# Statistics of a second token group's first norm: ones-matmuls on transposed tiles, or VectorE statistics of a token-major copy

### Which function is being tuned?

```
def rmsnorm(x, g):
    return x * lax.rsqrt(jnp.mean(x * x, axis=-1, keepdims=True) + EPS) * g

mod = c @ w_ada + b_ada
sh1, sc1, gt1, sh2, sc2, gt2 = split(mod, 6)
h = rmsnorm(x, g_pre_mix) * (1.0 + sc1) + sh1            # the "first norm"
proj = h @ w_in
u_pool, u_x, u_b, u_c, z_a, z_b = split(proj)
y_a = group_matmul(causal_multiscale_pool(u_pool), w_pool) * pool_scale
y_b = (u_b * causal_dwconv(u_c * u_x, conv_w, conv_b)) @ w_bout
merged = sigmoid(z_a) * y_a + sigmoid(z_b) * y_b
x = x + gt1 * rmsnorm(merged @ w_o, g_post_mix)          # second norm
h = rmsnorm(x, g_pre_ffn) * (1.0 + sc2) + sh2            # third norm
up = causal_dwconv(h @ w_up, ffn_conv_w, ffn_conv_b)
gate, val = split(up)
ff = (gelu(gate) * val) @ w_down
x = x + gt2 * rmsnorm(ff, g_post_ffn)                    # fourth norm
```

### Which lines change?

The means of squares of group 1's first norm no longer come from squares and ones-matmuls. The host also passes x token-major (`xrow`: partition p holds tokens 9p to 9p+8, 1024 channels each). During the merge stage of group 0, after each merge step of tile 0, VectorE takes mean and variance of one token column (`bn_stats` on two halves of 512 columns, `bn_aggr`), nine in all, from three buffers that the sync queue fills with 0.5 MB each. Mean squared plus variance gives the mean of squares; ScalarE takes the root of these 128 x 9 values; they are stored to DRAM (`rsd`) and read back as one row per tile, broadcast to all partitions. In the down projection of group 0 the ones-matmuls, ScalarE's squares and Ln/Exp of this norm are gone, and the norms of tiles 1 and 2 stand at (n, c) = (0, 6) and (1, 6) where they stood at (1, 4) and behind the last copies.

```
--- before.py
+++ after.py
@@ -30,6 +30,7 @@
 CW = 17
 EPS = 1e-6
 NSLOT = 13
+NTOK = 9
 N_CORES = 8
 CORE_TOK = 2048
 FS = 17
@@ -143,6 +144,8 @@
     tab = dram("tab", [128, 5 * CW])
     prm_d = dram("prm", [128, NPRM])
     cT = dram("cT", [128, 16])
+    xrow = dram("xrow", [128, NTOK * D])
+    rsd = nc.dram_tensor("rsd", [1, 128 * NTOK], F32, kind="Internal").ap()
     yT = nc.dram_tensor("yT", [NG, 128, NCH * NO], F32, kind="ExternalOutput").ap()
 
     tables = {}
@@ -167,6 +170,9 @@
         DER = buf("der", F32, 32)
         CTF = buf("ctf", F32, 16)
         CTB = buf("ctb", BF16, 16)
+        RST = buf("rst", F32, NTOK)
+        BNS = [buf(f"bns{s}", F32, 12) for s in range(2)]
+        BNA = buf("bna", F32, 2 * NTOK)
         ONES = buf("ones", BF16, 128)
         EPSB = buf("epsb", F32, 1)
         ZERO = buf("zero", F32, 16)
@@ -243,6 +249,8 @@
         TT = [area(TA, 2856 + 1428 * s, 357) for s in range(3)]
         RSB = [area(TA, 7140 + 1368 * s, 342) for s in range(2)]
         XST = area(SA, 32768, NCH * 357)
+
+        XTOK = [area(SA, 33312 + 4096 * s, D) for s in range(3)]
 
         UX = [area(SA, 12336 * s, NV) for s in range(2)]
         VV = [area(SA, 12336 * s + 4112, NV) for s in range(2)]
@@ -310,6 +318,9 @@
         RE, A0, A1, GE, GB = sem("r"), sem("tap2"), sem("taps"), sem("gelu"), sem("gbuf")
         FEA, FED = sem("ff_act"), sem("ff_dve")
         BM = sem("tmpb")
+        XTL = [sem(f"xtok{s}") for s in range(3)]
+        XTA = sem("xtok_mean")
+        XTS, RSL, RSQ, RSW, RBL = sem("xtok_sum"), sem("rst_ln"), sem("rst"), sem("rst_st"), [sem(f"rst_ld{n}") for n in range(NTILE)]
 
         def of_dn(*x):
             return FEA if (x[1] + x[2]) % 2 == 0 else FED
@@ -603,17 +614,11 @@
                 for c in range(3, NCH - TAILC):
                     for n in range(NTILE):
                         down(g, c, n)
-                        if (c, n) == (3, 0):
-                            ones(1, g + 1, 0)
                 for n in range(NTILE):
                     for c in range(NCH - TAILC, NCH):
                         down(g, c, n)
-                        if n == 1 and c == 4:
-                            ones(1, g + 1, 1)
                         if n >= 1 and c == 5:
                             ones(4, g, n - 1)
-                        if n == 2 and c == 6:
-                            ones(1, g + 1, 2)
 
         @block.scalar
         def _(e):
@@ -639,14 +644,17 @@
                     a.then_inc(*(HA.on(which, g, n) if c == 6 else HA.on(which, g, n, c)))
 
             def squares1(g, n):
-                if g == 0:
-                    e.wait_ge(*XF[n].at(g))
-                else:
-                    e.wait_ge(*XSL.at(n))
-                    e.wait_ge(*FULL.at("up", g - 1, NFF - 1, 1, NTILE - 1))
-                for c in range(NCH if g > 0 else 4):
-                    a = e.activation(hv(c, n, 0), xin(g, n, c), AF.Square)
+                e.wait_ge(*XF[n].at(g))
+                for c in range(4):
+                    a = e.activation(hv(c, n, 0), xs(n, c, 0), AF.Square)
                 a.then_inc(*SQA.on(1, g, n))
+
+            def roots_next():
+
+                e.wait_ge(*XTA.at("sums"))
+                e.activation(RST[:, :], RST[:, :], AF.Ln, bias=EPSB[:, 0:1]).then_inc(*RSL.on())
+                e.wait_ge(*RSL.at())
+                e.activation(RST[:, :], RST[:, :], AF.Exp, scale=-0.5).then_inc(*RSQ.on())
 
             def u_evac(g, c, n):
                 e.wait_ge(*FULL.at("p", g, c, n))
@@ -849,6 +857,8 @@
                         sig_b(g, n, 2)
                     if n == 1:
                         rs(2, g, 0, RSB[0])
+                        if g == 0:
+                            roots_next()
                     if n == 2:
                         rs(3, g, 0, RSA[0])
                         prenorm_h(2, g, 0, 16, 24)
@@ -920,28 +930,16 @@
                 for c in range(NCH - TAILC):
                     for n in range(NTILE):
                         evac4(g, c, n)
-                        if (c, n) == (2, 0):
-                            squares1(g + 1, 0)
                         if (c, n) == (3, 0):
-                            rs(1, g + 1, 0, RSA[0])
                             prenorm_h(1, g + 1, 0, 0, 0)
                 for n in range(NTILE):
                     for c in range(NCH - TAILC, NCH):
                         evac4(g, c, n)
-                        if n == 2 and c == 4:
-                            squares1(g + 1, 2)
-                        if n == 1 and c == 4:
-                            rs(1, g + 1, 1, RSA[1])
-                            prenorm_h(1, g + 1, 1, 0, 0)
+                        if n < 2 and c == 6:
+                            prenorm_h(1, g + 1, n + 1, 0, 0)
                         if n >= 1 and c == 5:
                             rs(4, g, n - 1, RSB[(n - 1) % 2])
-                        if n == 2 and c == 6:
-                            rs(1, g + 1, 2, RSA[0])
                     squares4(g, n, n - 1)
-                    if n == 0:
-                        squares1(g + 1, 1)
-                    if n == 2:
-                        prenorm_h(1, g + 1, 2, 0, 0)
 
         @block.vector
         def _(e):
@@ -973,8 +971,11 @@
             def prenorm_x(which, g, n, c, rst, acol, shcol):
                 first = 0 if which == 1 else XM
                 w = wide(n, first)
-                if c == 0:
-                    e.wait_ge(*RSY.at({1: 1, 2: 3}[which], g, n))
+                if c == 0 and which == 1:
+                    e.wait_ge(*XSL.at(n))
+                    e.wait_ge(*RBL[n].at())
+                elif c == 0:
+                    e.wait_ge(*RSY.at(3, g, n))
                 tt_free(which, g, n, c)
                 x = xin(g, n, c) if which == 1 else xs(n, c, first)
                 e.tensor_tensor(TT[c % 3][:, 0:w], x, rst[:, 0:w], ALU.mult).then_inc(*XN.on(which, g, n, c))
@@ -1065,6 +1066,24 @@
                         e.wait_ge(*MG.at("a", g, c // 2))
                     e.scalar_tensor_tensor(MRG[:, c * NM:(c + 1) * NM], U[c][:, 0:NM], prm(C_PSC + c),
                                            siga(g, c)[:, :], ALU.mult, ALU.mult).then_inc(*MG.on("a", g, c))
+
+            def token_sums(t):
+
+                e.wait_ge(*XTL[t % 3].at(t))
+                for h in range(2):
+                    m = e.bn_stats(BNS[t % 2][:, 6 * h:6 * h + 6], XTOK[t % 3][:, 512 * h:512 * h + 512])
+                m.then_inc(*XTS.on(t))
+                e.wait_ge(*XTS.at(t))
+                e.bn_aggr(BNA[:, 2 * t:2 * t + 2], BNS[t % 2][:, :]).then_inc(*XTA.on(t))
+
+            def token_squares():
+
+                e.wait_ge(*XTA.at(NTOK - 1))
+                pair = BNA[:, :].rearrange("p (t k) -> p t k", k=2)
+                mean, var = pair[:, :, 0], pair[:, :, 1]
+                e.tensor_tensor(RST[:, :], mean, mean, ALU.mult).then_inc(*XTA.on("squares"))
+                e.wait_ge(*XTA.at("squares"))
+                e.tensor_tensor(RST[:, :], RST[:, :], var, ALU.add).then_inc(*XTA.on("sums"))
 
             def merge_b(g, n, c):
                 i = n * NCH + c
@@ -1307,6 +1326,11 @@
                 for n in range(NTILE):
                     for c in range(NCH):
                         merge_b(g, n, c)
+                        if g == 0 and n == 0:
+                            token_sums(c)
+                            if c == NCH - 1:
+                                token_sums(NCH)
+                                token_squares()
                         if n == 2 and c < 2:
                             for k in range(4 * c, 4 * c + 4):
                                 prenorm_x(2, g, 0, k, RSA[0], 16, 24)
@@ -1362,9 +1386,9 @@
                 for n in range(NTILE):
                     for c in range(NCH - TAILC, NCH):
                         evac4(g, c, n)
-                        if n == 1 and c == 4:
+                        if n < 2 and c == 6:
                             for k in range(NCH):
-                                prenorm_x(1, g + 1, 1, k, RSA[1], 0, 0)
+                                prenorm_x(1, g + 1, n + 1, k, RSA[(n + 1) % 2], 0, 0)
                         if n == 1 and c == 6:
                             postnorm4(g, 0, 0, 5)
                         if n == 2 and c == 5:
@@ -1374,9 +1398,6 @@
                         postnorm4(g, 0, 5, NCH + 1)
                     if n == 2:
                         postnorm4(g, 1, 4, NCH + 1)
-                    if n == 2:
-                        for k in range(NCH):
-                            prenorm_x(1, g + 1, 2, k, RSA[0], 0, 0)
 
         @block.gpsimd
         def _(e):
@@ -1436,11 +1457,30 @@
                     e.wait_ge(*WFD.at("fold", p, 3))
                 e.dma_start(out=dr["w_fold"][p], in_=RING[slot["P", 0, p]][:, :]).then_inc(*WST[p].on(by=16))
 
+            for t in range(NTOK):
+                if t < 3:
+                    e.wait_ge(*CV.at(0, NCH - 1, 0))
+                else:
```

(28 more changed lines are left out.)

### Where does the old version spend its time?

The page is one execution under the profiler, slowest core; times in us unless marked ns, Lnnn a source line. Parts: engine busy times, 40 slices in busy tenths (PEclk is TensorE's granted clock), DMA queues, the critical chain, the costliest instruction groups (busy, mean ns, idle before and its releaser), DMA issues.

```text
span 1006.9 us, 19976 instructions; the slowest of 8 cores (1001.9 to 1006.9 us)
## 1 busy us (share of the span) xinstructions
PE 969.1 (96%) x7132; PEld 655.4 (65%) x7132; DVE 664.2 (66%) x974; ACT 535.2 (53%) x992; POOL 89.5 (9%) x175
## 2 busy tenths in 40 slices
PE   3799999999999999999999999999999999999996
PEld 3576666666666666666666666666666666666675
DVE  2578654536655998994379855453675599899347
ACT  1556322234577888882565332223558798787132
POOL 3002111100100011001010000000010100000000
PEclk9899999999999999999999999999999999999998
DMA  9989999821682865435559984340177374332204
GB/s 196 199 163 170 172 173 161 129 35 22 92 139 33 136 101 79 58 60 117 145 119 178 221 235 82 64 84 2 21 111 121 55 115 65 59 50 38 44 19 152
DMA packets 29249, 106.04 MB, mean 105 GB/s; under 512 B 3296, under 2 KB 5472, under 8 KB 27616
## 3 DMA queue, kind: packets, MB, share of 16 engines
q0 software_dynamic: 24192, 85.54, 51.5%
q1 hardware_dynamic: 4960, 19.22, 6.2%
HBM read 173.43 MB, written 10.49 MB: 183 GB/s over the span
## 4 chain that ended last, share of the span: by engine, by line
PE 89%; DMA 3%; DVE 3%; issue 3%; ACT 1%; POOL 0%; DVEq 0%; ACTq 0%; SPq 0%; POOLq 0%
PE ps L366 77%; PE ps L443 11%; DMA aX<-xT 2%; DMA aS<-xT 1%; PE ps L374 1%; PE ps L409 1%; DVE aS L1085 0%; DVE aS L993 0%; ACT aH L648 0%; DVE aG L1343 0%; DVE aS L1137 0%; ACT L677 0%; POOL ring L1395 0%; ACT aH L767 0%; ACT aH L773 0%
## 5 line engine op out<-in xcount | busy, mean ns | idle before, releaser
L366 PE MATMUL ps<-aH,ring 128*128 128x342 bf16 (+1 forms) x4416 | 656.8, 308 | 4.1 <-DVE ring L1057 2.1
L366 PEld LDWEIGHTS ps<-aH,ring 128*128 128x128 bf16 x4416 | 427.1, 97 | 219.4 <-issue 5.3
L443 PE MATMUL ps<-aG,ring 128*128 128x342 bf16 (+2 forms) x1166 | 155.1, 294 | 0.1
L443 PEld LDWEIGHTS ps<-aG,ring 128*128 128x128 bf16 x1166 | 108.5, 97 | 45.4 <-issue 0.4
L366 PE MATMUL ps<-aG,ring 128*128 128x342 bf16 x768 | 119.0, 307 | 2.5 <-ACT aS L677 1.9
L366 PEld LDWEIGHTS ps<-aG,ring 128*128 128x128 bf16 x768 | 73.9, 97 | 40.8 <-issue 3.8
L689 ACT ACTIVATE aS<-ps 128x342 f32<-128x342 f32 x156 | 62.4, 453 | 29.4 <-PE ps L366 29.1
L1281 DVE TENSOR_TENSOR aS<-ps,aS 128x342 f32<-128x342 f32 (+1 forms) x48 | 24.6, 515 | 58.4 <-PE ps L366 58.4
L677 ACT ACTIVATE aS<-ps 128x342 f32<-128x342 f32 x48 | 21.0, 457 | 68.6 <-PE ps L366 65.1
L689 ACT ACTIVATE aG<-ps 128x342 f32<-128x342 f32 x108 | 44.1, 454 | 22.4 <-PE ps L366 22.1
L1085 DVE TENSOR_TENSOR aS<-aS,aT 128x342 f32<-128x342 f32 (+1 forms) x88 | 44.2, 509 | 14.4 <-ACT aT L627 14.2
(11 more groups left out here) (94 smaller groups left out, 941.7 us busy)
## 6 DMA issues: line engine op xcount, KB each, us to landing
ring<-w_up POOLq DMA_DIRECT2D x44, 512.0 KB, 9.4
ring<-w_in POOLq DMA_DIRECT2D x40, 512.0 KB, 15.0
ring<-w_ada POOLq DMA_DIRECT2D x24, 512.0 KB, 18.5
ring<-w_down POOLq DMA_DIRECT2D x32, 352.0 KB, 5.4
yT<-aX SPq DMA_DIRECT2D x3, 1368.0 KB, 16.5
ring<-w_bout POOLq DMA_DIRECT2D x8, 512.0 KB, 6.7
ring<-w_o POOLq DMA_DIRECT2D x8, 512.0 KB, 7.3
aX<-xT POOLq DMA_DIRECT2D x2, 1368.0 KB, 30.6
```

The source lines that it names most:

```text
L366: m = e.matmul(ps[:, 0:cols], l, r, start=i == 0, stop=i == len(pairs) - 1)
L443: m = e.matmul(ps[:, 0:wide(n, XO)], wd(g, c, f), gb(f, n), start=f == 0, stop=f == NFF - 1)
```

### How fast was the old version?

| | |
|---|---|
| median of 3 runs | 1007.81 us (1007.28 to 1008.2) |
| profiled execution | 1008.43 us, span of the slowest core 1006.9 us |
| spans of the 8 cores | 1001.9 to 1006.9 us, granted TensorE clock 0.993 to 0.995 |
| TensorE busy | 969.1 us, 96% |
| VectorE busy | 664.2 us, 66% |
| ScalarE busy | 535.2 us, 53% |
| chain that ended last | TensorE 89%, DMA 3%, VectorE 3%, issue 3%, ScalarE 1% |
| DMA | 106.04 MB, mean 105 GB/s; the queue of the unconverted transfers (q1) 19.22 MB in 6.2% of 16 engines' span |

### What was predicted before the run?

The prediction took TensorE as the bound, busy for 96% of the span and 89% of the chain of waits. It summed 1007.8 - 5.9 + 3.3 to about 1005.2 us, range 1002 to 1010 us.

### Faster or slower?

Run time went up by 0.74%.

The changed kernel took 1015.99 us (median, 1015.07 to 1016.3) against 1008.0 us for the kernel before on the same chip: 8.0 us slower, ratio 1.0074 with a 95% interval of 1.0062 to 1.0087. The forecast was 1005.2 us, faster, with a range of 1002 to 1010 us.

The account below looks back on a forecast made before the run.

Parts of the forecast that it names:

- 5.9 us won in the down projection of the first group: Down projection of group 0: removed matmuls and two ended TensorE waits, less 0.8 us for VectorE, gain about 5.9 us.
- 3.3 us lost in the first merge stage: First merge stage: VectorE's lateness from nine token tiles plus their loading, about 3.3 us, all on TensorE's path.
- Loading 0.5 MB per tile adds perhaps 0.5 us: First merge stage: the token loads' own share of the predicted 3.3 us cost, perhaps 0.5 us.
- The strongest other way: First merge stage: slow token loads block VectorE, TensorE waits 9 to 10 us, about 1011 us; slower in all 0.18.
- The gain in the down projection: Down projection of group 0: matmuls removed and waits ended, less VectorE's added norms, put at about 5.9 us.
- The 24 removed matmuls: Down projection of group 0: three sums of squares of group 1 removed, 0.146 us per matmul, 3.5 us gained.
- the wait of 1.36 us behind the third tile's norm: Down projection, at 538.5 us: TensorE idle while ScalarE did the third tile's norm; the new order ends these 1.36 us.
- the wait of 1.86 us for ScalarE's squares: Down projection: TensorE idle 1.86 us for ScalarE's squares before the first removed sum; claimed to end.
- the forecast took off 0.8: Down projection: VectorE has two norms ahead of the last norm's tile 1 squares; 0.8 us subtracted from the gain.
- The step on VectorE's own work: First merge stage: about 1.5 us per token tile makes VectorE 2.5 to 3 us late at the eighth merge.

### Why was the prediction wrong?

The forecast was 1005.2 us: 5.9 us won in the down projection of the first group, 3.3 us lost in the first merge stage, where VectorE takes the statistics of nine token tiles between its merges. The kernel took 1015.99 us, 8.0 us more than before (1.0074, interval 1.0062 to 1.0087).

**The main cause: the token loads came late, and they stood ahead of the merges in VectorE's order.** In the trace of the changed kernel VectorE waits 2.42, 2.75 and 1.94 us for the first three loads, 7.1 us, and TensorE then 0.83 and 8.75 us for VectorE. With nothing changed but those three loads issued as soon as their buffers were free, the kernel took 1009.2 us, 0.9 us more than the kernel before and not 8.0. With all loads and waits but statistics of 16 columns in place of 512 it still took 1011.1 us. With every load and every statistic moved to stretches where VectorE was idle it took 1003.3 us.

**"Loading 0.5 MB per tile adds perhaps 0.5 us" was the step that failed.** The forecast gave no row for this term and did not look at the stretch in which the loads start. In its place the merge stage took 43.0 to 45.3 us with the loads against 35.1 us on seven of eight cores without them: 8 to 10 us, with the clock of TensorE that the longer wait cost. In the kernel before, the busy share of the DMA engines is 1.08 and 1.00 from 198 to 206 us, with weights at 174 to 179 GB/s, and 0.07 in the next 4 us. The change releases the loads at 192.8 us. The trace gives for the nine of them:

```profile
DMA to landing us min/median/max: 3.5/6.4/18.6
```

The third, issued within 1.1 us of the first, needed 18.6 us; the quickest, when the weights had landed, 3.5. The Trainium skill, in "DMA: Bandwidth & Descriptors", section "Queues, rings and completion order", says that each DMA engine takes turns, packet by packet, between the queues that have work for it. By that rule loads on the sync engine's queue get a share beside the weights on GpSimd's and not what is left behind them; the trace agrees: three tiles of 0.52 MB landed in the 19.7 us from 192.8 to 212.5 us, 80 GB/s, while the engines moved 217 to 236 GB/s in all from 198 to 210 us. No run left the weights out, so that it was they that slowed the loads is read from the trace; that the late loads cost the time is shown by the runs.

**The strongest other way was named, and was the one that came.** The prediction said that loads might come every 3.5 us or slower, VectorE block ahead of the merges and TensorE wait 9 to 10 us, with 1011 us. TensorE waited 9.6 us on the slowest core. The wait was right, though all slower outcomes together had been given a chance of only 0.18. As the reason it named all cores reading at once; what the trace shows is the core's own weights in the same stretch, and no run tells whether the other cores' reads add to it. The time was 5 us short, for the two reasons that follow.

**The clock was left out of the sum.** TensorE's granted clock went from 1.00 to 0.50 (2.4 to 1.2 GHz) in the 8.75 us of idle time and was still there in the 4 us after it: the 72 matmuls of the output projection took 13.41 us and not 10.62. Over the cores the merge stage is 10.5 to 12.7 us longer and idle time is 8.1 to 9.7 of it, so the clock adds 1.7 to 3.1 us. The Trainium skill, in "TensorE: Matmul & The Clock Gate", section "What's actually happening", has the engine fall to 1.2 GHz when it idles; the windows of this case agree (0.50 at 222 to 230 us). The sum of the forecast's other way held the wait alone.

**The gain in the down projection was put at 5.9 us; most cores show 4.0.** The 24 removed matmuls gave their 3.5 us, and the wait of 1.36 us behind the third tile's norm went. But the wait of 1.86 us for ScalarE's squares stood in the trace of the slowest core alone; another core had 1.11 us and six had none. And the new wait of TensorE for VectorE's squares of the fourth norm is 1.31 us, where the forecast took off 0.8. Per core the down projection went from 82.6 to 80.2 us and the stretch behind it from 389.2 to 387.6 us. With everything off the path the whole kernel gained 4.9 us (interval of the ratio 0.9937 to 0.9972), between the two figures. That would fit a wait on one or two cores which counts for part of its length in the time of the slowest core; no run shows this by itself.

**The step on VectorE's own work held.** The forecast was 1.5 us for a token tile and 2.5 to 3 us of lateness at the eighth merge, all of it paid by TensorE. Two statistics and an aggregate take 1.56 us (202.45 to 204.01 us), a step 2.60 us against TensorE's 2.32. With the loads left out the eighth merge starts 18.2 us after the first, against 15.1 us in the kernel before, so it is 3.1 us late. TensorE waits 2.37 us of that on every core. The rest is taken up by the 0.9 us that lay between the last merge and the output projection in the kernel before, which the forecast had read and not taken off. That kernel took 1007.4 us, no measurable change: this cost alone uses up most of the down projection's gain.

What stays open: with the down projection's change alone, no loads and no statistics, the kernel took 1005.7 us, 2.3 us more than with all of them off the path. On two cores the third tile of x came late from memory and TensorE waited 3.1 and 3.5 us for the squares behind it, on the other six 1.7 us; why is not known.

### What carries over to other kernels?

A transfer is priced in the stretch where it is issued: look at the DMA share of the windows around its release, and release it when its buffer is free, not when its reader is near. Work added to an engine that is "only" 66% busy must not stand ahead of what the bottleneck waits for, above all if it can itself wait for memory; the same change made the kernel 8.0 us slower with the nine tiles between the merges, and 4.9 us faster with them where VectorE was idle. Before a wait from one core's trace goes into a sum, look for it on the other cores, and add the clock to any wait of TensorE of a few microseconds.

### What did the runs show of the hardware?

- The granted clock can fall behind a wait of 2.37 us: in the kernel without loads all eight cores had the same wait, one lost the clock (0.83 and 0.60 in two windows of 3 us, 1.7 us of time), seven did not. With the first three loads issued early, three cores with waits of 2.8 to 3.1 us kept it (72 matmuls in 10.6 us) and five with 3.8 to 5.2 us lost it (12.3 to 13.0 us). With the statistics behind the merges, a wait of 2.55 us cost four of eight cores another 1.2 us.
- A statistics instruction of 512 float32 columns takes about 0.65 us, the aggregate of two 0.21 us, and a pair with its aggregate runs every 1.5 us back to back.
- A load of 0.5 MB landed 3.5 us after issue at best and 18.6 us at worst, within one stage of one kernel; the worst was the third of three issued within 1.1 us into a stretch with a DMA share of 1.0.
